# A modulation between the two halves of a product, and its column sums two modulations later

**Profiler page.** One profiled execution on the slowest core, in us unless ns is written; L12 is line 12 of the kernel. 1 busy time (PEld: TensorE's weight loads), 2 busy tenths in 40 slices (PEclk: granted clock), 3 DMA queues, 4 the chain that ended last, 5 costly groups with the idle time before them and its releaser, 6 DMA issues.

```text
span 3078.5 us, 33756 instructions
## 1 busy us (share of the span) xinstructions
PE 2826.4 (92%) x13053; PEld 2274.7 (74%) x13053; DVE 1421.9 (46%) x2742; ACT 1107.7 (36%) x2075; POOL 991.5 (32%) x669
## 2 busy tenths in 40 slices
PE   5999999599999999999979998678898999999998
PEld 4777877488787887888867755446686888888886
DVE  5444444446454464453544467979524211212224
ACT  5111112344344433443443557854524212122122
POOL 2222232354434344343422444231223323233231
PEclk7999999899999999999989998899999999999998
DMA  5332332322222222222221220000111111111111
GB/s 201 89 82 69 83 96 62 106 70 69 57 65 61 57 69 57 57 69 57 62 77 41 73 60 14 8 1 1 62 48 35 42 55 52 45 55 37 55 40 68
DMA packets 302777, 185.22 MB, mean 60 GB/s; under 512 B 11742, under 2 KB 296986, under 8 KB 301338
## 3 DMA queue, kind: packets, MB, share of 16 engines
q1 hardware_dynamic: 301466, 178.88, 19.9%
q10 hardware_dynamic: 1152, 4.19, 0.4%
HBM read 169.77 MB, written 13.28 MB: 59 GB/s over the span
## 4 chain that ended last, share of the span: by engine, by line
PE 76%; DVE 11%; issue 3%; POOL 3%; ACT 3%; DMA 2%; SPq 1%; DVEq 0%; POOLq 0%; ACTq 0%
PE psum L1289 64%; PE psum L1405 3%; PE psum L1354 2%; DVE top_t L1872 2%; DVE work_t L1874 2%; DMA w_raw_t<-in_conv_w_in 1%; POOL w_lo_t L2356 1%; PE psum L1383 1%; PE psum L1527 1%; DVE w_raw_t L1589 1%; PE psum L1422 1%; PE psum L1497 1%; PE psum L1344 1%; DVE w_raw_t L1586 1%; SPq L2455 1%
## 5 line engine op out<-in xcount | busy, mean ns | idle before, releaser
L1289 PE MATMUL psum<-h_hi_t,w_hi_t 128*128 128x512 f32 x2576 | 1048.6, 407 | 75.2 <-POOL w_lo_t L2356 47.9
L1289 PE MATMUL psum<-h_hi_t,w_lo_t 128*128 128x512 f32 x2576 | 1018.5, 395 | 0.0
L1289 PE MATMUL psum<-h_lo_t,w_hi_t 128*128 128x512 f32 x2576 | 1017.4, 395 | 0.0
L2356 POOL TENSOR_TENSOR w_lo_t<-w_raw_t,w_hi_t 128x1024 fp32r<-128x1024 f32 (+4 forms) x223 | 484.0, 2170 | 1639.2 <-ACT w_hi_t L2031 1639.2
L1289 PEld LDWEIGHTS psum<-h_hi_t,w_hi_t 128*128 128x128 f32 x2576 | 492.8, 191 | 189.0 <-issue 55.8
L1289 PEld LDWEIGHTS psum<-h_hi_t,w_lo_t 128*128 128x128 f32 x2576 | 491.7, 191 | 107.4
L1289 PEld LDWEIGHTS psum<-h_lo_t,w_hi_t 128*128 128x128 f32 x2576 | 492.8, 191 | 98.1 <-issue 0.5
L2031 ACT ACTIVATE w_hi_t<-w_raw_t 128x1024 fp32r<-128x1024 f32 (+4 forms) x223 | 211.5, 949 | 525.0 <-DMA w_raw_t<-in_conv_w_in 245.2
L1671 DVE SCALAR_TENSOR_TENSOR x_t<-psum,mod_t,x_t 128x512 f32<-128x512 f32 x128 | 95.9, 750 | 304.9 <-PE psum L1289 304.8
L2147 ACT ACTIVATE prob_t<-prob_t,stat_t 128x256 f32<-128x256 f32 (+2 forms) x192 | 88.2, 460 | 241.3 <-DVE stat_t L1753 241.3
L1718 DVE TENSOR_TENSOR rot_t<-psum,cos_t 128x512 f32<-128x512 f32 x96 | 66.1, 689 | 209.8 <-PE psum L1289 191.8
(11 more groups left out here) (260 smaller groups left out, 3904.3 us busy)
## 6 DMA issues: line engine op xcount, KB each, us to landing
w_raw_t<-in_dil_w_in SPq DMA_DIRECT2D x64, 512.0 KB, 4.3
w_raw_t<-in_ada_w SPq DMA_DIRECT2D x48, 512.0 KB, 5.6
w_raw_t<-in_f_w_in SPq DMA_DIRECT2D x44, 512.0 KB, 3.8
w_raw_t<-in_conv_w_in SPq DMA_DIRECT2D x32, 512.0 KB, 4.5
w_raw_t<-in_w_mod SPq DMA_DIRECT2D x32, 512.0 KB, 5.6
w_first_t<-in_w_mod SPq DMA_DIRECT2D x8, 1024.0 KB, 14.0
x_park<-x_t SPq DMA_DIRECT2D x2, 4096.0 KB, 12.0
x_t<-x_park SPq DMA_DIRECT2D x16, 512.0 KB, 6.1
```

What stands on the lines that cost most here:

```text
L1289: done = e.matmul(bank_of(room), wp[:, s, k, :], ap[:, k, half_of(h)], start=(k == 0 and i == 0), stop=(k == kt - 1 and i == 2))
L2356: e.tensor_tensor(w_lo[:, s, 0:kt, :], w_raw[:, n % RAW, 0:kt, :], w_hi[:, s, 0:kt, :].bitcast(F32), ALU.subtract).then_inc(*up("w_lo", n))
```

**Timings so far.**

| what | value |
|---|---|
| median of 3 runs | 3075.14 us (3074.67 to 3078.99) |
| the profiled execution | 3080.3 us, span 3078.5 us |
| TensorE busy | 2826.4 us, 92% of the span |
| VectorE busy | 1421.9 us, 46% |
| ScalarE busy | 1107.7 us, 36% |
| GpSimd busy | 991.5 us, 32% |
| mean granted TensorE clock | 0.956 |

**Computes.**

```python
def adaln_pre_norm(x, c, g, w_mod, b_mod):
    mod = jax.nn.silu(c) @ w_mod + b_mod
    shift, scale, gate = jnp.split(mod, 3, axis=-1)
    h = rms_norm(x, g, NORM_EPS) * (1.0 + scale[:, None, :]) + shift[:, None, :]
    return h, gate

def short_conv_mixer(h, w_in, conv_k, w_out):
    b_gate, c_gate, xin, z = jnp.split(h @ w_in, 4, axis=-1)
    t = c_gate * xin
    conv = lax.conv_general_dilated(t, conv_k...)          # 3 taps, per channel
    return (b_gate * conv * jax.nn.silu(z)) @ w_out

# per layer: x = x + gate[:, None, :] * y
```

**Patch.** In the convolution, a modulation is handed to `product` as `beside`, and stands in the plan between the steps of the product's first half and those of its second, instead of behind the product. `finish_sum` takes the oldest unfinished sum, not the newest, and a modulation is now preceded by the column sum of two modulations earlier. The sums left at the end of a group are no longer finished there: the first group's go on into the second, and the second's stand behind two of its output products. The first two modulations still follow the first pair of products.

```diff
-    def product(self, ring, source, role, *key):
+    def product(self, ring, source, role, *key, beside=None):
+
         n = self.take_block()
         self.look_ahead()
         for h in range(NH):
...
             room = self.half(ring, n, h, source, until)
             self.add(role, *key, n, h, room)
             self.after_product(role, key, h)
+            if beside and h == 0:
+                beside()
             self.next_waiting()
...
-    def finish_sum(self):
-        if self.unfinished:
-            line, col, a = self.unfinished.pop()
+    def finish_sum(self, left=0):
+        if len(self.unfinished) > left:
+            line, col, a = self.unfinished.pop(0)
             self.add("mod_sum", line, col, a, self.take(self.all_rooms, "mod", col))
             self.acc_free[a] = ("mod_part_read", col)
...
+        self.finish_sum(1)
         a = self.n_sums % 2
         self.n_sums += 1
         self.add(f"mod_{line}", col, c_col, n, a, self.acc_free[a])
-        self.finish_sum()
         self.unfinished.append((line, col, a))
...
                 if c == 0:
                     self.product_pair(ring, ("h", "x"), [("conv_c", (c,)), ("conv_x", (c,))], False)
                     one()
+                    one()
                 else:
-                    self.product(ring, ("h", "x"), "conv_c", c)
-                    one()
-                    self.product(ring, ("h", "x"), "conv_x", c)
-                one()
+                    self.product(ring, ("h", "x"), "conv_c", c, beside=one)
+                    self.product(ring, ("h", "x"), "conv_x", c, beside=one)
                 self.add("conv_taps", c)
-                self.product(ring, ("h", "x"), "conv_z", c)
-                one()
-                self.product(ring, ("h", "x"), "conv_b", c)
-                one()
+                self.product(ring, ("h", "x"), "conv_z", c, beside=one)
+                self.product(ring, ("h", "x"), "conv_b", c, beside=one)
                 for h in range(NH):
                     self.add("conv_y", c, h)
-            self.finish_sum()
             for d in range(KD):
                 self.product(ring, ("y", g), "out", f"conv{g}", d)
+                if g and d in (1, 2):
+                    self.finish_sum()
```

**Outcome.** Change in run time: -1.0%.

The changed kernel takes 3043.76 us (median of 4 runs, 3039.11 to 3047.52) against 3074.9 us (median of 4 runs, 3072.94 to 3078.99): a ratio of 0.9895 with a 95% interval of 0.9883 to 0.9908, or 31 us by the medians and 32 by the ratio. The profiled execution is one of 3047.1 us, and that of before one of 3080.3.

A forecast was written before the change was run, and what follows sets the result against it. TensorE was taken to bound the kernel, held up in the convolution by a ring of buffers. Gains of 11.6 and 9.3 us in the two groups and 7.7 us at each group end made 36 us: 3039 us, range 3031 to 3053.

The forecast's parts named there:

- the main cause: Convolution: the loop from eviction to next product takes 11.5 us against a product's 11.16; starting it 5.4 us earlier ends steady-state weight waits.
- the path to the end of the span: After the convolution: all 36 us lie on the path, since the next stage begins when the last output product is added.
- what frees the group ends: Ends of both product groups: the wait for the last modulation's column sum and the slow half go when the sum comes later.
- The first group of products: Pair's end to first group's end: 14 products, 170.7 us against 156.1 without waits, about 3 us wait left; gain 11.6 us.
- The second group: Second group of the convolution: 16 products take 187.7 us against 178.4; gain 9.3 us.
- The group ends: First group's end: 5.3 us wait, then a 2.72 us half taking 5.17; 7.7 us go, the same assumed for the second.
- room for a modulation between two evictions: VectorE in the convolution: a modulation of 3 to 5 us fits between two evictions 5.4 us apart.
- The other way that the prediction named: Mid-product: modulation's weights not landed, 8 channels each lose 4.4 us, 35 less 15 of group ends, 3095 us; slower: 0.03.

**Why the prediction was right.**

It said 3039 us in a range of 3031 to 3053, and 3043.76 was measured. It had the main cause and the size of each term; two of its steps, on the path to the end of the span and on what frees the group ends, did not hold as stated. Its steps stand to the two traces as follows.

- The main cause: before, TensorE stood waiting in the convolution for weights whose buffer had been given free too late. A block of weights goes into one of three raw buffers, and the one that it needs is given free by a modulation, work of VectorE on a block of its own in the same buffers, which came behind a whole product. From that product's last eviction (VectorE taking its result) through the modulation, the load (4.4 us) and the two splits into a high and a low part passed 11.5 us (130.81 to 142.31) and up to 13.8 (153.49 to 167.32), while the one product that ran in between lasts 11.15. With the modulation at half product the same loop takes 12.9 us in the stretch read but has 16.8, and the weights are there 3.8 us early. TensorE's waits for weights fell from 13.2 us to 2.9, which is one wait at the start, and the part of the change that moves the modulations, run alone, took 3041.07 us, a ratio of 0.9877 (0.9863 to 0.9892).
- The first group of products, from the end of the first pair on, was to gain 11.6 us, with about 3 us of wait left at the start: 170.74 less 158.99 us is 11.75, with 2.9 us of wait left.
- The second group was to gain 9.3 us: 187.68 less 178.03 is 9.65.
- The group ends were to gain 7.7 us each, 5.3 of wait and 2.4 of slow clock: the first gained 8.4 (11.09 to 2.72), the second 7.6 (from the last eviction to the last addition, 51.6 us before and 44.0 after).
- VectorE was to have room for a modulation between two evictions: it had, with 0.22 to 2.29 us to spare ahead of the second halves' evictions of products x and b. The other way that the prediction named, a modulation's weights not landed at mid-product, did not come about: VectorE waited ahead of none of the 32 multiplies.

The sum of these is 37.4 us against 36.3 forecast. What failed is the step that put all of it at the end of the span: 31 to 32 us were measured. The profiled execution of the changed kernel was 38.5 us ahead at 1603 us and only 33.4 us at the end. It lost 5 us in stages that the change does not touch, where the kernel with only the modulations moved gained 4.3 us (36.6 to 40.9 us ahead). There the same matmuls ran at another granted clock: between 1603 and 2338 us of the kernel before, TensorE was busy for 625.0 us at 0.92, in the changed kernel for 629.6 at 0.91, and with only the modulations moved for 615.4 at 0.93. So the difference to the forecast is of the size of the scatter between executions, which was 8.5 us for the kernel before alone, and two of the changed kernel's four runs, at 3039.1 and 3040.4 us, came out at the forecast; why the clock in those stages differs from one execution to the next stays open.

The prediction gave the group ends to the later column sums (a modulation's tile is summed by TensorE, which waited 5.3 us there for the last one). That step was too narrow: the runs say that either part does it. With the modulations moved and the sums as before, no wait was left at the group ends, because the last modulation is then done early: VectorE had been idle for 1.31 us when the group's last eviction began at 240.14 us. The sums moved alone gave 3061.08 us, some 18 us less by its ratio of 0.994: the group ends, and 4.4 us in the first group, while the waits for weights stayed (14.2 us, 2.9 of them at the start). Beside moved modulations the later sums are worth 2.4 us in the first group, and in the whole time that can't be told from scatter (3041.07 us without them).

Not the order on VectorE as such counts but the time in the loop. With the order of before and the modulation cut to its last add (2.3 us and more out of the loop, the results not the reference's), TensorE waited for no weights, a channel took 44.5 us instead of 47 to 49, and the kernel took 3041.79 us.

A third of the gain is not waiting. From the pair's end to the last output product TensorE's idle time fell by 25.3 us (28.2 to 2.9), and its busy time for the same matmuls by 12.1 us (433.8 to 421.7): matmuls behind a wait ran slower, at a granted clock of 0.97 in the mean over that stretch, and 1.00 after. Counting products at their undisturbed 11.15 us, as the prediction did, takes both in; adding up the waits of the trace would have given 25.

**What to carry to other kernels.**

Where a ring of buffers serves two kinds of blocks, look at which consumer gives a slot free, and time the loop from there to the product that the slot feeds next; if that is longer than what runs meanwhile, move the consumer earlier in the plan before buying a buffer (no kernel here had a fourth one). Price such a change by the undisturbed time of the work less what it takes now, since the waits in the trace leave out what follows them at a slower clock. When a change has two parts that remove the same wait, their gains do not add (at the start of the next stage the two parts alone were 35.5 and 22.2 us ahead of the kernel before, both together 38.0).

**What the runs showed of the hardware beside that.**

The clock behind a wait. After 5.3 us without a product, at the first group's end before, TensorE's next 5.17 us ran at a granted clock of 0.54 of full speed, and with the modulations moved alone a stretch of 2 us (84.5 to 86.5) behind a wait of 3.5 us showed 0.50, which is the lower level, 1.2 of 2.4 GHz. Behind waits of 0.96 us (the short modulation, at the group's end) and of 2.9 us (the start of the changed kernel) the clock stayed at 1.00. But behind a wait of only 1.82 us in the kernel before, ahead of the product at 167.32, the stretch from 169 to 171 us showed 0.50, and that product took 12.74 us instead of 11.15; so the length of the wait alone does not tell which level follows. The Trainium skill, in "TensorE: Matmul & The Clock Gate", section "What's actually happening", says that the array's clock is gated between those two levels by how busy the engine has been, the slow one being the default; the 0.50 and 1.00 in these windows agree.

VectorE held by GpSimd. The modulation's multiply takes 1.22 us as a rule, but up to 3.11 us in the changed kernel; there GpSimd's low part was under way as it started. GpSimd and VectorE there:

```profile
419.95 2.39 POOL L2357 TENSOR_TENSOR w_lo_t<-w_raw_t,w_hi_t 128x1024 fp32r<-128x1024 f32 x1 [2.54 <-ACT w_hi_t L2032]
```

```profile
420.31 3.11 DVE L1587 TENSOR_TENSOR w_raw_t<-w_raw_t,silu_c_t 128x1024 f32<-128x1024 f32 x1
```

From the end of the one (422.34) to the end of the other (423.42) are 1.1 us, nearly the whole undisturbed multiply. The Trainium skill, in "SBUF — State Buffer", section "Who interferes with whom", says that a VectorE instruction with two inputs in SBUF contends with a GpSimd instruction that reads SBUF, that the ports they share are an exclusive lock, and that the order of issue decides which of the two blocks. The trace agrees: the one that began later took 1.9 us longer than its 1.22. Another multiply that began under a low part, at 154.26 us, took 2.69 us and also ended 1.1 us after it. Moving the modulations moved these meetings too, and they cost TensorE nothing: it had no wait from 92.59 us to the end of the second group.
